# One block of the output product inside the mixers of a hybrid decoder layer, with smaller moves

## The edit

The four PSUM banks that gather the output product now last through the program (`kept.banks`), and each phase uses them. The weights and columns of the convolution's block are split inside the mixers: ScalarE makes the high parts, GpSimd the low parts. Its 24 matmuls run at four places near the end of the mixers, and six idle products stand at the end, two ahead of the last two transposes of the selected branch, and five in the output phase, which begins with block 1. The own keys are rotated before the own queries exist, the first chunk's shared keys are read before its compressed ones, and some semaphores are shared.

```diff
+class First:                          # lasts from the mixers to the end
+        self.dn_hi = m.sb("down_hi_even", [P, FT, D], F32R)
+        self.dn_lo = m.sb("down_lo_even", [P, FT, D], F32R)
+        self.t_hi = m.sb("convT_hi", [P, 2, T], F32R)
+        self.t_lo = m.sb("convT_lo", [P, 2, T], F32R)
...
             w_low(NKEY + 1)
             w_low(NKEY + 2)
+            pool.wait_ge(rot_in, 16 * OWN_TILES)
+            pool.wait_ge(ret_read, 2 * NC)
+            pool.wait_ge(rotated, PREFIX_TILES)
+            for i in range(OWN_TILES):
+                rotate_own(i, kept.ret_kv[:, i, 0:RW])
             w_low(NKEY + 3)
...
             for i in range(OWN_TILES):
-                for x in (kept.z_own[:, i, Z_RQ:Z_RQ + RW], kept.ret_kv[:, i, 0:RW]):
...
+                rotate_own(i, kept.z_own[:, i, Z_RQ:Z_RQ + RW])
...
-                take_kv(n)
-                take_keys(n)
+                if n == 0:
+                    take_keys(n)
+                    take_kv(n)
+                else:
+                    take_kv(n)
+                    take_keys(n)
...
-BUSY = {"second": 0, "pack": 0, "keys": 0, "select": 0, "row": 0}
+BUSY = {"second": 0, "pack": 0, "keys": 0, "select": 0, "row": 0, "turn": 2, "end": 6, "output": 5}
...
-    "SMMVMSSMMSVMSMSMVMMVMVMMVVLLMtSTTOSSVSSOVSVSVVVSSVSSVSSVSVSV",
-    "SnVVVSVoVLTVLOTO")
+    "SMMVMSSMMSVMSMSMVMMVMVMMVVLLMtSTTOSSnVSSOxxVSVSxVVVSSVSSVSSV",
+    "SVSVSVVVSVoVLTxVLTOxOxx")
...
+            "x": [("down", 0, "weights"), ("down", 1, "weights"), ("down", 0, "columns")]
+            + [("down", bank, "product") for bank in range(4)]}
...
+                elif kind == "down":
+                    if step[2] == "product":
+                        if u == 0:
+                            pe.wait_ge(down_low, 3)
+                            pe.wait_ge(maxima_read, len(plan.maxima_n))
+                            pe.wait_ge(window_read, len(plan.units))
+                        t, c = divmod(u, 2)
+                        rows, cols = slice(t * P, (t + 1) * P), slice(c * BANK, (c + 1) * BANK)
+                        for k in range(2):
+                            for n, (left, w) in enumerate(((first.t_hi, first.dn_hi), (first.t_hi, first.dn_lo),
+                                                           (first.t_lo, first.dn_hi))):
+                                mm = nc.tensor.matmul(kept.banks[u][:, :], left[:, k, rows], w[:, k, cols],
+                                                      start=k == 0 and n == 0, stop=False, skip_group_check=True)
+                        mm.then_inc(down_sum, 1)
...
+                    if branch == SLC and plan.lifts_n[u, SLC] >= 2:
+                        pe.wait_ge(score_read, len(plan.scores_n))
+                        keep_busy(score_ps[0][:, :], BUSY["turn"])
                     pe.wait_ge(lift_done[branch], plan.lifts_n[u, branch] + 1)
...
+            keep_busy(score_ps[0][:, :], BUSY["end"])
+            pe.wait_ge(down_sum, 4)
...
-            down_high(0)
-            nc.scalar.copy(t_hi[:, CONV_K[0]:CONV_K[-1] + 1, :], conv_y[:, :, :]).then_inc(t_hi_done, 1)
+            down_high(1)
             for q in range(len(TURNED_K) // 2):
...
-            down_high(1)
             up_high(0)
...
-            for d in range(OUT_BLOCKS):
-                pe.wait_ge(t_lo_done, d + 1)
-                k = slice(ahead.ORDER[d] * FT, (ahead.ORDER[d] + 1) * FT)
-                down(d, t_hi[:, k, :], t_lo[:, k, :], d == 0, d == OUT_BLOCKS - 1)
+            for _ in range(BUSY["output"]):
+                nc.tensor.matmul(turn_ps[3][:, :], first.t_hi[:, 0, 0:P], first.t_hi[:, :, :], start=True, stop=True)
+            for d in range(1, OUT_BLOCKS):
+                pe.wait_ge(t_lo_done, d)
+                k = slice((d - 1) * FT, d * FT)
+                down(d, t_hi[:, k, :], t_lo[:, k, :], False, d == OUT_BLOCKS - 1)
```

More of the change, by code:

```diff
@@ L113, in chain, with __init__ @@
     return link
+class Output:
+    def __init__(self, m, ahead):
+        KT, FB, D = ahead.w_up.shape[2], ahead.FB, ahead.w_out.shape[1]
+        FT, T = FB // P, OWN_TILES * P
+        self.x2 = m.sb("x2", [P, OWN_TILES, D])
+        self.squares = m.sb("squares", [P, OWN_TILES, D], BF16)
+        self.h_hi = m.sb("x2T_hi", [P, KT, T], F32R)
+        self.h_lo = m.sb("x2T_lo", [P, KT, T], F32R)
+        self.up_hi = m.sb("up_hi", [P, 2, KT, FB], F32R)
+        self.up_lo = m.sb("up_lo", [P, 2, KT, FB], F32R)
+        self.dn_hi = m.sb("down_hi_odd", [P, FT, D], F32R)
+        self.dn_lo = m.sb("down_lo_odd", [P, FT, D], F32R)
+class First:
+    def __init__(self, m, lasting, ahead):
+        D = ahead.w_out.shape[1]
+        FT, T = ahead.FB // P, OWN_TILES * P
+        self.dn_hi = m.sb("down_hi_even", [P, FT, D], F32R)
+        self.dn_lo = m.sb("down_lo_even", [P, FT, D], F32R)
+        self.t_hi = m.sb("convT_hi", [P, 2, T], F32R)
+        self.t_lo = m.sb("convT_lo", [P, 2, T], F32R)
 class Kept:
-    def __init__(self, m, S, ident, conv_y):
+    def __init__(self, m, S, ident, conv_y, banks, ahead):
         NT = S // P
-        self.ident, self.conv_y = ident, conv_y
+        self.ident, self.conv_y, self.banks = ident, conv_y, banks
+        self.stored = m.sem("stored")
+        with ExitStack() as stack:
+            self.output = Output(Space(m.nc, stack, "out"), ahead)
         self.k_gains = m.sb("k_gains", [P, HEAD])
@@ L238, in projection_phase @@
         tables_in = m.sem("tables_in")
+        rot_in = m.sem("rot_in")
         early_in = m.sems("early_in", 4)
@@ L420, in _ @@
                 .then_inc(consts_in, 16)
-            sp.dma_start(kept.which[:, :], a["which"]).then_inc(which_in, 16)
+            sp.dma_start(kept.which[:, :], a["which"]).then_inc(consts_in, 16)
             for n in range(NC):
@@ L441, in _ @@
             load_x(NC + 1)
+            for i in range(OWN_TILES):
+                rows = slice((FIRST_OWN + i) * P, (FIRST_OWN + i + 1) * P)
+                sp.dma_start(kept.own_rot[:, i, :, :], a["prefix_rotation"][rows, 0:2 * HEAD]
+                             .rearrange("p (c d) -> p c d", c=2)).then_inc(rot_in, 16)
             load_w(NKEY + 3)
@@ L464, in _ @@
             windows.load_kv(sp, a, kv_scratch, 1)
-            sp.wait_ge(tables_in, 16 * (2 * OWN_TILES + 2))
+            sp.wait_ge(tables_in, 16 * (OWN_TILES + 2))
         @block.gpsimd
@@ L488, in key_root, with rotate_own @@
                     .then_inc(k_rstd_done, 1)
+            def rotate_own(i, x):
+                cos = kept.own_rot[:, i, 0, :].unsqueeze(1).to_broadcast([P, RET_HEADS, HEAD])
+                sin = kept.own_rot[:, i, 1, :].rearrange("p (e two) -> p e two", two=2)
+                x = x.rearrange("p (h d) -> p h d", d=HEAD)
+                xp = x.rearrange("p h (e two) -> p h e two", two=2)
+                tp = q_turned.rearrange("p h (e two) -> p h e two", two=2)
+                for two in range(2):
+                    nc.gpsimd.tensor_tensor(tp[:, :, :, two], xp[:, :, :, 1 - two],
+                                            sin[:, :, two].unsqueeze(1).to_broadcast([P, RET_HEADS, HEAD // 2]),
+                                            ALU.mult)
+                link(nc.gpsimd.tensor_tensor(q_summed, x, cos, ALU.mult))
+                link(nc.gpsimd.tensor_tensor(x, q_summed, q_turned, ALU.add))
             def rotate(t):
@@ L527, in _ @@
             for n in range(NC):
+                if n == OWN_STEP:
+                    w_low(NKEY)
+                key_root(n, KH)
                 if n < OWN_STEP:
                     root(n + 1)
-                else:
-                    w_low(NKEY)
-                key_root(n, KH)
                 for t in range(2 * n, min(2 * n + 2, PREFIX_TILES)):
@@ L545, in _ @@
             w_low(NKEY + 7)
-            pool.wait_ge(tables_in, 16 * (2 * OWN_TILES + 2))
             pool.wait_ge(own_read["act"], 3)
-            pool.wait_ge(rotated, PREFIX_TILES)
             pool.wait_ge(k_turned, NC + 1)
             for i in range(OWN_TILES):
-                cos = kept.own_rot[:, i, 0, :].unsqueeze(1).to_broadcast([P, RET_HEADS, HEAD])
-                sin = kept.own_rot[:, i, 1, :].rearrange("p (e two) -> p e two", two=2)
-                for x in (kept.z_own[:, i, Z_RQ:Z_RQ + RW], kept.ret_kv[:, i, 0:RW]):
[L554 to L562, removed]
+                rotate_own(i, kept.z_own[:, i, Z_RQ:Z_RQ + RW])
         @block.scalar
@@ L851, in _ @@
             w_low(3, 1)
-            dve.wait_ge(consts_in, 16 * 5)
+            dve.wait_ge(consts_in, 16 * 6)
             dve.wait_ge(gate_split, 1)
@@ L1291, in window_row, with mixers_phase @@
         return [("maximum", u, WIN, fill) for fill in self.max_fills(u, WIN)] + [("row", u, WIN)]
-def mixers_phase(nc, a, kept, windows, kv_scratch, mixed, ahead):
+def mixers_phase(nc, a, kept, windows, kv_scratch, mixed, ahead, first):
     plan = Plan(OWN_TILES)
@@ L1375, in mixers_phase @@
         score_ps = [m.ps(f"score{b}", [P, BANK]) for b in range(2)]
```

(87 more changed lines are left out.)

74 lines of the change are left out of this document (26 added, 48 removed).

## What the kernel has to compute

```python
h = rms_norm(x, norm_mix); z = h @ w_in                     # D_MODEL 1024, SEQ 2048
y_ret  = retention(r_q, r_k, r_v, r_g)                      # 256 columns, rotated q and k
y_conv = c_b * conv3(c_c * c_h)                             # 256 columns, causal, width 3
y_nsa  = nsa(q, k_c, v_c, k_s, v_s, k_w, v_w, gates, ...)   # 512 columns, three sparse branches
mixed = concat([y_ret, y_conv, y_nsa]); x = x + mixed @ w_out
h = rms_norm(x, norm_mlp); x = x + square(relu(h @ w_up)) @ w_down
```

## Baseline

| | us |
|---|---|
| median of 3 runs | 649.91 |
| lowest and highest run | 635.72, 650.35 |
| profiled execution, its own time | 637.4 |
| its span on the slowest core (core 5) | 635.6 |
| PE busy in the span | 609.6 (96%) |
| DVE, ACT, POOL busy | 314.4, 249.7, 216.2 |
| projection (to the first instruction of the mixers) | 0 to 281.2 |
| mixers | 281.2 to 417.2 |
| output phase | 417.2 to 635.6 |

### Its profile

One profiled execution on the slowest core, in us unless ns is written; L12 is line 12 of the kernel. 1 busy time (PEld: TensorE's weight loads), 2 busy tenths in 40 slices (PEclk: granted clock), 3 DMA queues, 4 the chain that ended last, 5 costly groups with the idle time before them and its releaser, 6 DMA issues. The chain is left out here.

```text
span 635.6 us, 9211 instructions; the slowest of 8 cores (624.4 to 635.6 us)
## 1 busy us (share of the span) xinstructions
PE 609.6 (96%) x3697; PEld 516.9 (81%) x3697; DVE 314.4 (49%) x536; ACT 249.7 (39%) x392; POOL 216.2 (34%) x187
## 2 busy tenths in 40 slices
PE   8798999999999999989999999969899999999997
PEld 4687989889899899977874555458899989999896
DVE  3346426335335554564669777175474243443513
ACT  4543414425414443604353244453544343342420
POOL 0354614505507415880200010020262533425341
PEclk9898999999999999988889999969899999999999
DMA  8955144142280638814400000036376545455301
GB/s 196 243 181 182 35 158 133 35 137 84 104 244 37 214 87 186 220 24 113 153 2 0 2 0 1 0 133 206 132 246 211 200 154 201 175 198 200 111 22 67
DMA packets 27980, 79.88 MB, mean 126 GB/s; under 512 B 3810, under 2 KB 10978, under 8 KB 25890
## 3 DMA queue, kind: packets, MB, share of 16 engines
q1 hardware_dynamic: 27938, 79.29, 40.2%
HBM read 76.13 MB, written 3.15 MB: 125 GB/s over the span
## 5 line engine op out<-in xcount | busy, mean ns | idle before, releaser
L2162 POOL TENSOR_TENSOR out_down_lo<-lasting_down_raw,out_down_hi 128x2048 fp32r<-128x2048 f32 x17 | 78.9, 4644 | 162.8 <-ACT out_down_hi L2212 162.8
L2338 PE MATMUL out_up<-out_x2T_hi,out_up_hi 128*128 128x256 f32 x256 | 73.1, 286 | 1.9 <-DVE out_x2T_lo L2281 1.9
L2338 PE MATMUL out_up<-out_x2T_hi,out_up_lo 128*128 128x256 f32 x256 | 73.2, 286 | 0.0
L2338 PE MATMUL out_up<-out_x2T_lo,out_up_hi 128*128 128x256 f32 x256 | 73.1, 285 | 0.0
L726 DVE SCALAR_TENSOR_TENSOR proj_xT_lo<-proj_x_raw,proj_gain,proj_xT_hi 128x256 fp32r<-128x256 f32 x80 | 47.8, 665 | 24.3 <-ACT proj_xT_hi L581 24.3
L936 PE MATMUL proj_ks<-proj_w_head_hi,proj_xT_hi 128*128 128x256 f32 x192 | 54.7, 285 | 3.6 <-POOL proj_w_head_lo L474 3.6
L2212 ACT CAST out_down_hi<-lasting_down_raw 128x2048 fp32r<-128x2048 f32 x20 | 38.1, 1907 | 46.9 <-PE out_acc L2320 44.3
L936 PE MATMUL proj_ks<-proj_w_head_lo,proj_xT_hi 128*128 128x256 f32 x192 | 54.6, 285 | 0.0
L936 PE MATMUL proj_ks<-proj_w_head_hi,proj_xT_lo 128*128 128x256 f32 x192 | 54.4, 283 | 0.0
L2292 DVE TENSOR_SCALAR out_relu<-out_up 128x512 f32<-128x512 f32 x16 | 11.1, 692 | 86.7 <-PE out_up L2338 86.7
L936 PE MATMUL proj_ret<-kept_w_tail_hi,proj_xT_hi 128*128 128x512 f32 x128 | 51.3, 401 | 1.1 <-DVE kept_w_tail_lo L719 1.1
(11 more groups left out here) (388 smaller groups left out, 1499.3 us busy)
## 6 DMA issues: line engine op xcount, KB each, us to landing
lasting_up_raw<-in_w_up_blocks SPq DMA_DIRECT2D x16, 1024.0 KB, 6.1
lasting_down_raw<-in_w_down SPq DMA_DIRECT2D x16, 1024.0 KB, 6.1
proj_x_raw<-in_x_chunks SPq DMA_DIRECT2D x20, 512.0 KB, 8.0
proj_x_nat<-in_x_rows SPq DMA_DIRECT2D x16, 512.0 KB, 5.3
proj_w_raw<-in_w_blocks SPq DMA_DIRECT2D x12, 512.0 KB, 7.1
proj_w_late<-in_w_blocks SPq DMA_DIRECT2D x8, 512.0 KB, 10.0
lasting_down_raw<-in_w_out SPq DMA_DIRECT2D x4, 1024.0 KB, 7.4
kept_w_early<-in_w_blocks SPq DMA_DIRECT2D x4, 512.0 KB, 13.3
```

The costliest lines, as they stand in the source:

```text
L2162: return sub(dn_lo[:, d % 2, :, :], dn_raw[:, d % 2, :, :], dn_hi[:, d % 2, :, :].bitcast(F32), ALU.subtract)
L2338: mm = nc.tensor.matmul(up_ps[n % 2][:, j * T:(j + 1) * T], w[:, n % 2, k, cols], h[:, k, :], start=k == 0 and i == 0, stop=k == KT - 1 an ...
```

## On the chip

The edit cost 1.5% of the run time.

| | before | after |
|---|---|---|
| median, us (lowest to highest, 4 runs each) | 642.82 (634.56 to 650.35) | 644.68 (643.62 to 645.42) |
| ratio to before, 95% interval | 1 | 1.0149 (1.0119 to 1.0179) |
| profiled execution: time, span of its slowest core | 637.4, 635.6 | 643.62, 641.8 |
| PE busy in that span | 609.6 | 611.3 |

The change made the kernel 1.5% slower. Two of the four runs of before lie near 650 us, as runs do in which cores of one die have a lower granted clock; the ratio leaves these out, and that is why it says more than the two medians.

A forecast was written before the change was run, and what follows sets the result against it. TensorE was taken to bound the kernel, with only its standing and lower-clock time to win. 1.4 + 1.5 us, about 3 us, off the quickest run's 635.7 us gave 633 us, range 629 to 648 us.

The forecast's parts named there:

- The step that failed: Mixers: the block's 24 matmuls are moved, not removed, about 5.2 us at full clock; the mixers end some 4 us later.
- that outcome, 639 us: Mixers and output phase: added steps delay ScalarE and VectorE, block 1's wait drops the clock; 5.2 us more, 639 us.
- First term: Start of the mixers: with the keys rotated earlier on GpSimd, the mixers start about 1.4 us sooner.
- Second term: Mixers and output phase: moving the block's 24 matmuls partly into standing time gains about 1 to 2 us, summed as 1.5.
- More if the idle products hold the clock: Gap at the output phase: idle products holding the clock up would gain more than 1 to 2 us; no size given.

## Looking back

### Why the prediction was wrong

The forecast was a gain of about 3 us; the measured change is a loss of 1.5%, some 9 us. 644.68 us lies within the stated range only because that range was wide, 629 to 648 us; the forecast of a gain had the wrong sign.

- **The main cause.** The change moved the convolution's VectorE work in the mixers' list from behind the second query tile's gathering step to ahead of it. TensorE's next value product reopens the bank which that step must first read, so it stands for 8.0 us in one piece (7.9 to 8.0 on every core), and runs some 5 us near half clock (granted clock 0.57) after it. With the convolution put back, and the split of its columns moved back a few steps with it, the wait is gone and the kernel takes 0.9999 of the time before; the convolution moved early in the kernel before, with nothing else, makes it 1.0137. Both directions were run, so this is shown.
- **The size of it.** In the kernel before the convolution takes 4.7 us on VectorE; in the changed one 8.6, because GpSimd's split of the moved block's weights runs beside it. With that split moved away the wait was 4.0 us and the ratio 1.0095, so the place costs one half of the wait and the neighbour the other. The Trainium skill ("SBUF — State Buffer", section "Who interferes with whom") says that a VectorE instruction with two inputs in SBUF contends with a GpSimd instruction that reads SBUF, and that the order of issue decides which of the two blocks. The trace agrees: GpSimd's two instructions take about 2.5 us each, and a VectorE instruction of 0.42 us, which starts 0.3 us after the second of them, takes 2.45 and ends 0.3 us after it.
- **The step that failed.** "The block's 24 matmuls are not removed but moved ... the mixers end some 4 us later": this priced the move by TensorE's matmuls alone. That price was about right: with the convolution put back and the idle products left out, the last part of the mixers takes 4.2 us more than in the kernel before (31.9 against 27.7). But the change also moved the convolution, whose result the block needs, ahead of a gathering step, and the sum had nothing for that; it cost 10.2 us of this stage (43.4 against 33.2). VectorE's rows of before had its length and its place: 4.7 us, behind both gathering steps. Nor was the early place needed: with the convolution put back, the block's columns were split at 403.9 us and its first product began at 409.3. The prediction did warn that added steps may delay the list on ScalarE and VectorE, but priced that outcome, 639 us, by the output phase's clock and not from these rows; and 5.2 us on top of its sum of 632.8 us are 638.0, not 639.
- **First term, the mixers start 1.4 us sooner because GpSimd's rotation of the keys no longer ends last.** About right for the wait that it was read from: TensorE's wait there fell from 2.5 us in the median core (1.7 to 4.6) to 0.9. As a price of the projection's changes it was too small: these alone, ahead of the old mixers and output phase, take 0.9911 of the time before (0.9883 to 0.9939), some 5.6 us. With the convolution put back the whole change still takes 0.9999, as the second term loses what this one gains.
- **Second term, a gain of 1 to 2 us from the moved block.** Wrong in sign. With the convolution put back, against the projection's part alone, the last part of the mixers takes 5.5 us more (33.2 against 27.7; 1.3 of them are idle products), the output phase reaches its first product 1.9 us later after its start (6.7 against 4.8), and the stage from there to the up product takes 4.5 us less (23.1 against 27.6): a loss of 2.9 us by the stages (the two ratios, 0.9999 and 0.9911, lie 5.6 us apart). The mechanism was foreseen (block 1 waits for GpSimd's low part, here 4.0 us, and the clock falls behind it, 0.60 and 0.55 in the windows from 435 to 439 us of the changed kernel), but it had no price in the sum: the 5.2 us of the 24 matmuls less the 4 us in the mixers are already its gain, while the output phase saved 2.6 us (4.5 less 1.9) and not 5.2.
- **More if the idle products hold the clock.** They don't pay: with the convolution put back and without them the ratio is 0.9950 (0.9927 to 0.9973) against 0.9999 with them, and the stage that ends the mixers is 1.3 us shorter. The stage of the first output products is the same with and without them.

What stays open: which part of the projection's change gains what goes beyond the shorter wait (the ratio says 5.6 us, the stages of the two traces 2.8), and why the convolution moved early in the kernel before costs more time than its stage shows (the stage shows 6.1 us; the ratio on 635 us is 8.7, at its lower end 6.4).

### What to carry to other kernels

When a product is moved to an earlier place, list every engine's steps that move with it. Ask of each whether it has to, and look on each engine at what it now stands in front of: here the second gathering step stood behind 8.6 us of convolution, and the step that frees a bank is the one to look for. An engine that is half idle (VectorE is busy 48% here) still decides the time at the point where one of its steps is the next that TensorE needs. Work given to GpSimd "for free" should be laid beside VectorE work that nobody waits for: the same split stretched the convolution as much behind the gathering steps, and TensorE did not wait there.

### What the runs showed of the hardware

- A VectorE instruction of 0.42 us with two tensors from SBUF took 2.45 us beside GpSimd subtractions; with GpSimd's work moved elsewhere it took 0.42 again. GpSimd's two subtractions took 4.9 us together beside it and 4.7 alone.
- A faster producer need not make a kernel faster: with VectorE making block 1's low part, TensorE's first output product came 1.8 us sooner, but it then waited 1.1 to 4.1 us for block 2 (for whose load ScalarE waited 5.31 us on the slowest core), and the kernel took 1.0216 of the time before, against 1.0149 with GpSimd making it. The two intervals overlap.
- Behind a stand the granted clock of TensorE fell and came back: to 0.57 for the 5 us behind the 8.0 us stand in the mixers, to 0.60 and 0.55 in the 4 us from 435 us on, behind the 4.0 us stand in the output phase. There the distance between matmuls of 512 columns rose from 0.23 to 0.43 us. Without the idle products the clock still fell, to 0.50, behind a stand of 5.1 us.
